# Where split weights lie in SBUF, modulo 256 bytes, against the activations they multiply

## The chip, the cores and the metric

The kernel runs on one core of a Trainium2 chip. Its engines are TensorE (PE: products, with weight loads shown as PEld), VectorE (DVE), ScalarE (ACT), GpSimd (POOL) and SyncE (SP, which issues the transfers). The metric is the time of one execution on the device in microseconds (us), the median of the runs. All operands of the engines lie in SBUF, 128 partitions of which each instruction uses the same byte range; "address" below is the byte offset in a partition.

## What is computed

Two transformer blocks on 256 tokens of width 1024, all in float32. The first is a layer with four attention branches, the second has two layers (a convolution module and a differential attention), each followed by attention to a memory of 256 tokens and a gated feed-forward. By far the most work is in dense products of activations with weight matrices:

```
h = rms_norm(x, norm_g) * (1.0 + scale) + shift            # first block
a_q, a_kv, ..., d_z = split(h @ w_in)                      # four attention branches
term_i = sigmoid(h @ w_merge[i]) * (y_i * silu(z_i) @ w_br[i])
x = x + gate * (sum(term_i) @ w_out)
...
for i in range(2):                                         # second block
    x = x + (conformer_conv or diff_attention)(rms_norm(x))
    q, k, v = rms_norm(x) @ w_q[i], mem @ w_k[i], mem @ w_v[i]
    x = x + softmax_attention(q, k, v) @ w_o[i]
    h = rms_norm(x)
    x = x + (silu(h @ w_gate[i]) * (h @ w_up[i])) @ w_down[i]     # 1024 x 2816, 2816 x 1024
```

## The kernel before

**Split products.** To keep float32 accuracy, most dense products are made of three products of a faster number type, float32r: each operand is split into a high part and a low part (the rest), and low x high, high x low and high x high are summed in PSUM. The activations are split once per stage into operands named H (normalised activations), mem (the memory), o_mem (attention output to the memory), hidden (the feed-forward's middle) and y_op (branch outputs). The weights come in chunks of 4 row tiles by 512 columns (1 MB). SyncE loads a chunk into one of four slots w_raw; ACT copies it, rounded, into one of three slots w_high (L562); DVE writes the difference into the slot w_low of the same number (L572). The order of chunks is a fixed list, `weight_plan`, and every engine works through it.

**Three forms of product.** TensorE loads one operand of 128 x 128 as stationary (LDWEIGHTS) and streams the other past it (MATMUL). The load for the next product can run beside the current MATMUL.

- *Turned* (in `pe_block`, L638, items with a token tile t): 128 tokens of activations are stationary, up to 512 weight columns move. In the profile's names `product<-w_high,H 128x512`: the moving operand stands first, the stationary second.
- *Still* (in `pe_block`, L638, items FEATURES): 128 weight columns are stationary, 256 tokens of activations move. `product<-H,w_high 128x256`.
- *Apart* (`pe_apart`, L675 and L677, only in the feed-forward's gate and up): weights stationary too. The high weights meet both parts of the activations in one MATMUL of 2 x 256 columns, which puts their sums side by side; the low weights meet the high activations, 256 columns. Each tile is one such pair.

For the first two the products are issued as

```
for xs, ws in ((x.low, high), (x.high, low), (x.high, high)):
    ...
    mm = pe.eng.matmul(bank[:, off:off + wide], a, r, ...)
```

so that two products of three use w_high and one uses w_low. The long run of turned products on hidden is the feed-forward's down projection, those on mem are the memory's values (stationary mem) and keys (moving mem).

**Addresses.** `layout` gives out SBUF in order from one arena; `sb` takes the next bytes, `to_line` moves on to a multiple of LINE = 512 bytes, or to `past` bytes behind one. Adding up the sizes gives each tensor's start. All chunk rows and tiles step by multiples of 512 bytes (one chunk with rows of 396 numbers aside), so the start of a product's operand modulo 256 is that of its tensor:

| tensor | start modulo 256, before |
|---|---|
| H, y_op | 0 |
| w_raw, w_high, w_low (all slots) | 64 |
| hidden, mem | 64 |
| o_mem | 96 |
| w_first (first chunks), X, HN | 64 |
| common (identity and masks) | 0 |

The *distance* of a form is the start of the next stationary operand minus the start of the moving one, modulo 256. Before: turned on H and y_op 192, on o_mem 32, on hidden and mem 0; still on H 64, on mem 0; apart 64 for both of the pair.

Some products are not split but plain float32 (the convolution's first product, L2452; transposes, scores): they show twice in the profile, as two passes of each. L2452 has whole_conv (start 0) moving and w_raw (64) stationary; L2499 has conv_out moving and mean_of stationary, distance 224.

Of the kernel before, what the change touches and what calls it, by code (L numbers as in the profile page):

```python
# [20 lines left out]
NH = 4  # L21
BW = NH * HD
# [7 lines left out]
FF = 2816  # L30
FT = FF // P
CK, CN = 4, 512
LINE = 512
RMS_EPS, LN_EPS = 1e-6, 1e-5
# [12 lines left out]
W_A_Q, W_A_KV, W_A_G, W_A_Z = 0, 256, 640, 652  # L47
# [46 lines left out]

def chunks(w, tiles, cols):

    view = w.rearrange("(k p) n -> p k n", p=P)
    return [([(view[:, f:min(f + CK, tiles), c:c + n], n) for c, n in cols], min(CK, tiles - f), None) for f in range(0, tiles, CK)]

# [17 lines left out]
def weight_plan(w):  # L117

    plan = []

    def add(m, *blocks, tiles=KT):
        for cols in blocks:
            plan.extend(chunks(m, tiles, cols))

# [5 lines left out]

    def even(m, tiles=KT):
        add(m, *[[(c, CN)] for c in range(0, D, CN)], tiles=tiles)
# [6 lines left out]
    add(w_in, [(W_B_Q, 384)], [(W_B_V, 384)])  # L139
    add(w_in, [(W_A_KV + 3 * HD, HD), (W_A_KV + 5 * HD, HD + 3 * NH + BW)], [(W_A_Q, BW + 3 * HD), (W_A_KV + 4 * HD, HD)])  # L140
# [9 lines left out]
    add(w["mem_w_k_2"][0], [(CN, CN)])  # L150

# [6 lines left out]
    def memory(layer):  # L158
        even(w["mem_w_k_2"][layer])
        even(w["mem_w_v_2"][layer])  # L160

    def memory_use(layer):
        even(w["mem_w_q_2"][layer])
        square(w["mem_w_o_2"][layer])

    def feed(layer):
        g, u, d = w["ffn_w_gate_2"][layer], w["ffn_w_up_2"][layer], w["ffn_w_down_2"][layer]
        for f in range(2):
            plan.extend(chunks(m, KT, [(0, CN)])[f] for m in (g, u))
        for c in range(CN, FF - CN + 1, CN):  # L170
            add(g, [(c, CN)])
            add(u, [(c, CN)])
        c = FF // CN * CN
        gv, uv = (m.rearrange("(k p) n -> p k n", p=P) for m in (g, u))
        for f in range(0, KT, CK):
            plan.append(([(gv[:, f:f + CK, c:FF], FF - c), (uv[:, f:f + CK, c:FF], FF - c)], CK, None))
        even(d, tiles=FT)
# [101 lines left out]
class Kernel:  # L279
# [3 lines left out]
    def __init__(self, nc, ctx, w, out):  # L283
        self.nc, self.ctx, self.w, self.out = nc, ctx, w, out
        self.told, self.sems, self.dry = {}, {}, True
        self.plan = weight_plan(w)
        self.split = [i for i, (_, _, into) in enumerate(self.plan) if into is None or into[0] == "whole"]
        self.whole_weights = {into: i for i, (_, _, into) in enumerate(self.plan) if into}
        self.in_raw = [i for i, (_, _, into) in enumerate(self.plan) if into is None or into[0] != "whole"]
# [17 lines left out]

    def to_line(self, past=0):

        self.at += (past - self.at) % LINE  # L310

# [8 lines left out]
    def stat(self, name, n):  # L320
        if name not in self.st:
            self.stat_at += n
            assert self.stat_at <= 728, self.stat_at
            self.st[name] = self.stats[:, self.stat_at - n:self.stat_at]
        return self.st[name]

    def tell(self, event, at):
# [31 lines left out]
    def layout(self):  # L359
# [10 lines left out]
            ops[name] for name in ("first", "merged", "conv", "ln", "kv", "q", "att"))  # L370
        self.H_mem, self.H_ffn = ([ops[f"{name}{layer}"] for layer in range(2)] for name in ("mem", "ffn"))
        self.common = self.sb("common", [P, COMMON_W])
        self.ident, self.ones, self.causal, self.invfreq, self.half = (
            self.common[:, at:at + n] for at, n in (COMMON[name] for name in ("ident", "ones", "causal", "invfreq", "half")))
        self.w_raw = [self.sb(f"w_raw{i}", [P, CK * CN]) for i in range(self.N_RAW)]
        self.w_first = [self.sb(f"w_first{i}", [P, CK * CN], at=self.at + 4 * CK * CN * i) for i in range(self.N_SPLIT)]
        self.w_high = [self.sb(f"w_high{i}", [P, CK * CN], F32R) for i in range(self.N_SPLIT)]
        self.w_low = [self.sb(f"w_low{i}", [P, CK * CN], F32R) for i in range(self.N_SPLIT)]
        self.X, self.HN = self.sb("X", [P, NT, D]), self.sb("HN", [P, NT, D])
        self.gains_at = self.at  # L380
        self.gains = [self.sb(f"gain{i}", [P, D]) for i in range(2)]
        self.stats, self.stat_at, self.st = self.sb("stats", [P, 728]), 0, {}
        self.vector_rows = self.sb("vector_rows", [N_VECTOR_ROWS, P])
# [15 lines left out]
        self.layout_branches()  # L399
        self.limit = self.top - 8 * KT * S  # L400
        self.mem_op = Operand("mem", self.pair("mem", KT, at=self.limit))
# [15 lines left out]
    def layout_branches(self):  # L417
# [14 lines left out]
        self.z = {b: self.sb("z_" + b, two) for b in "cd"}  # L432
        self.z["b"], self.gates_z = self.z["d"], self.sb("gates_z_a", [P, NT, 3 * NH + BW])
        self.gates, self.z["a"] = self.gates_z[:, :, 0:3 * NH], self.gates_z[:, :, 3 * NH:]
# [7 lines left out]
        self.part, self.sink = self.v_c[:, 0, :], self.sb("sink_row", [P, NH])  # L442

    def layout_second(self):
# [102 lines left out]
def raw_of(k, i):  # L547
    return chunk_view(k, k.w_raw[k.raw_at[i] % k.N_RAW], i)


def chunk_view(k, t, i):
    pieces, nk, _ = k.plan[i]
    n = sum(n for _, n in pieces)
    return t[:, 0:nk * n].rearrange("p (k n) -> p k n", k=nk)


def act_split(k, n):

    if n < len(k.split):
        i, j = k.split[n], n % k.N_SPLIT  # L560
        k.act.wait_ge(("weights", i), ("multiplied", n - k.N_SPLIT) if n >= k.N_SPLIT else None)
        k.act.eng.activation(chunk_view(k, k.w_high[j], i), raw_of(k, i), ACT.Copy).then_inc(  # L562
            *k.act.tells("weights_high", ("weights high", i)))


def vec_split(k, n, gate=True):

    if n < len(k.split):
        i, j = k.split[n], n % k.N_SPLIT
        raw, high, low = raw_of(k, i), chunk_view(k, k.w_high[j], i), chunk_view(k, k.w_low[j], i)  # L570
        k.vec.wait_ge(("weights high", i), ("weights", i), ("multiplied", n - k.N_SPLIT) if n >= k.N_SPLIT else None)
        k.vec.eng.tensor_tensor(low, raw, high.bitcast(F32), ALU.subtract).then_inc(*k.vec.tells("weights_low", ("weights low", i)))  # L572
        if gate and i + 1 < len(k.plan) and k.plan[i + 1][2] and k.plan[i + 1][2][0] == "gate":
            vec_modulation(k, *k.plan[i + 1][2])
# [36 lines left out]
def pe_block(k, key, x, tiles, items, order=None, inside={}, early={}):  # L611
# [47 lines left out]
def pe_apart(k, key, ring, x):  # L659
# [5 lines left out]
    for step, first in enumerate(range(0, KT, CK)):  # L665
        i = pe.chunk
        pe.chunk += 1
        high, low = (chunk_view(k, t[i % k.N_SPLIT], k.split[i]) for t in (k.w_high, k.w_low))
        pe.wait_ge(("weights low", k.split[i]), x.ready(step))
# [2480 lines left out]
def sp_program(k):  # L3150
# [3 lines left out]
    for i, (pieces, _, into) in enumerate(k.plan):  # L3154
        at = 0
        if into == ("first", 0, CK):
            sp.eng.dma_start(k.X[:, :, :], w["x"][0].rearrange("(t p) n -> p t n", p=P)).then_inc(*k.landed("load_x", "x loaded"))
        if into and into[0] == "whole":
            n = k.split.index(i)
# [65 lines left out]
```

## Time and profile before

| | |
|---|---|
| median of 3 runs | 1131.63 us (1131.33 to 1131.89) |
| profiled execution | 1130.84 us |
| its span, first to last instruction | 1129.5 us |
| TensorE busy | 1099.9 us (97%) |
| DVE, ACT, POOL busy | 759.2, 548.7, 49.2 us |
| granted TensorE clock, mean | 0.999 |

Two things help in reading it. A product's row in the profile ends when its results are out, so the rows of neighbouring products overlap by some 160 ns: the distance between their starts is the time that one adds to the run, and the x of a window counts the rows that are open at its edges too. And the busy time of an engine is a union, so a run of products without a pause shows as fully busy whatever the distance between their starts.

### The profile page before, as it was taken

What the parts mean: (1) busy time and instruction counts of PE and PEld (TensorE: products, weight loads), DVE (VectorE), ACT (ScalarE), POOL (GpSimd) and SP (SyncE); (2) the same over time, 40 slices, a digit from 0 to 9 for tenths busy, and PEclk for the clock granted to TensorE, in tenths of its full rate; (3) what the DMA queues carried; (4) which work ended last, traced back from release to release, by engine and by line L of the source; (5) the groups of instructions that cost most, each with busy time, mean ns of one, the idle gap of its engine ahead of it and who ended that gap; (6) DMA issues with size and microseconds to landing.
All of it is one profiled execution on the core that took longest, in us unless ns stands there. A gap on an engine that the chain in (4) does not pass through costs nothing.

```text
span 1129.5 us, 15034 instructions
## 1 busy us (share of the span) xinstructions
PE 1099.9 (97%) x6141; PEld 947.7 (84%) x6141; DVE 759.2 (67%) x1049; ACT 548.7 (49%) x782; POOL 49.2 (4%) x82
## 2 busy tenths in 40 slices
PE   3999999999999999999999999999999999999997
PEld 3689978787898888988988988788988989888986
DVE  4637776865679998555687855556967545778743
ACT  2347644344451446555434444556664546444442
POOL 3021000000010000000000000000011000000000
PEclk9999999999999999999999999999999999999999
DMA  9965454755655404534655555544444436555450
GB/s 330 357 184 171 128 192 149 270 172 167 222 166 157 149 1 172 199 114 126 187 180 184 188 204 188 179 173 150 149 150 162 138 114 203 187 186 187 146 189 38
DMA packets 118359, 195.08 MB, mean 173 GB/s; under 512 B 6298, under 2 KB 39218, under 8 KB 118289
## 3 DMA queue, kind: packets, MB, share of 16 engines
q1 hardware_dynamic: 115728, 187.51, 50.0%
q0 software_dynamic: 2560, 6.60, 2.2%
q8 instruction: 48, 0.79, 0.3%
q14 instruction: 23, 0.18, 0.0%
HBM read 193.04 MB, written 1.05 MB: 172 GB/s over the span
## 4 chain that ended last, share of the span: by engine, by line
PE 90%; DVE 4%; ACT 3%; DMA 1%; issue 1%; POOL 1%; SPq 0%; ACTq 0%; DVEq 0%; POOLq 0%
PE product L638 55%; PE small L675 5%; PE product L675 5%; PE product L2452 5%; PE product L677 3%; PE small L677 3%; PE small L2476 2%; PE product L940 2%; ACT w_high L562 1%; PE small L785 1%; PE small L2017 1%; DMA w_raw<-in_w_ada 1%; PE small L700 1%; DVE w_low L572 1%; PE small L1387 1%
## 5 line engine op out<-in xcount | busy, mean ns | idle before, releaser
L572 DVE TENSOR_TENSOR w_low<-w_raw,w_high 128x2048 fp32r<-128x2048 f32 (+3 forms) x160 | 349.9, 2190 | 178.3 <-ACT w_high L562 176.7
L562 ACT ACTIVATE w_high<-w_raw 128x2048 fp32r<-128x2048 f32 (+3 forms) x160 | 292.5, 1832 | 184.1 <-PE product L638 148.4
L638 PE MATMUL product<-w_high,H 128*128 128x512 f32 (+2 forms) x736 | 240.5, 394 | 0.2 <-DVE w_low L572 0.2
L638 PEld LDWEIGHTS product<-w_high,H 128*128 128x128 f32 x736 | 138.0, 188 | 29.5 <-issue 2.2
L638 PE MATMUL product<-H,w_high 128*128 128x256 f32 x816 | 149.7, 282 | 0.2 <-ACT queries_keys L1034 0.2
L638 PE MATMUL product<-w_low,H 128*128 128x512 f32 (+2 forms) x368 | 142.9, 388 | 0.0
L638 PEld LDWEIGHTS product<-H,w_high 128*128 128x128 f32 x816 | 126.8, 189 | 2.2 <-issue 1.3
L638 PE MATMUL product<-H,w_low 128*128 128x256 f32 x408 | 114.2, 280 | 0.0
L675 PE MATMUL small<-H,w_high 128*128 128x512 f32 x256 | 90.8, 397 | 0.0
L675 PE MATMUL product<-H,w_high 128*128 128x512 f32 x256 | 90.8, 397 | 0.0
L638 PEld LDWEIGHTS product<-w_low,H 128*128 128x128 f32 x368 | 69.3, 188 | 12.2 <-issue 0.2
L638 PEld LDWEIGHTS product<-H,w_low 128*128 128x128 f32 x408 | 76.7, 188 | 0.3
L2620 DVE SCALAR_TENSOR_TENSOR conv_out<-conv_in,taps,conv_out 128x256 f32<-128x256 f32 x179 | 73.9, 477 | 0.9
L677 PE MATMUL product<-H,w_low 128*128 128x256 f32 x256 | 71.9, 281 | 0.0
L677 PE MATMUL small<-H,w_low 128*128 128x256 f32 x256 | 71.9, 281 | 0.0
L638 PE MATMUL product<-w_high,hidden_low 128*128 128x512 f32 x176 | 68.6, 390 | 0.0
L638 PE MATMUL product<-w_high,hidden_high 128*128 128x512 f32 x176 | 68.5, 389 | 0.0
L638 PE MATMUL product<-w_low,hidden_high 128*128 128x512 f32 x176 | 68.5, 389 | 0.0
L675 PEld LDWEIGHTS small<-H,w_high 128*128 128x128 f32 x256 | 48.1, 188 | 11.9
L675 PEld LDWEIGHTS product<-H,w_high 128*128 128x128 f32 x256 | 48.1, 188 | 11.7
L2452 PE MATMUL product<-whole_conv,w_raw 128*128 128x256 f32 x256 | 55.5, 379 | 0.0
L2452 PEld LDWEIGHTS product<-whole_conv,w_raw 128*128 128x128 f32 x256 | 48.6, 190 | 6.6
(394 smaller groups left out, 1735.8 us busy)
## 6 DMA issues: line engine op xcount, KB each, us to landing
w_raw<-in_ffn_w_gate SPq DMA_DIRECT2D x20, 1024.0 KB, 5.1
w_raw<-in_ffn_w_up SPq DMA_DIRECT2D x20, 1024.0 KB, 5.1
w_raw<-in_ffn_w_down SPq DMA_DIRECT2D x20, 1024.0 KB, 5.1
w_raw<-in_w_merge SPq DMA_DIRECT2D x16, 1024.0 KB, 5.1
w_raw<-in_w_ada SPq DMA_DIRECT2D x16, 512.0 KB, 9.9
w_raw<-in_mem_w_k SPq DMA_DIRECT2D x8, 1024.0 KB, 5.1
w_raw<-in_mem_w_v SPq DMA_DIRECT2D x8, 1024.0 KB, 5.0
w_raw<-in_conv_w_pw SPq DMA_DIRECT2D x16, 512.0 KB, 5.3
```

The lines of the kernel that those rows point to most:

```text
L562: k.act.eng.activation(chunk_view(k, k.w_high[j], i), raw_of(k, i), ACT.Copy).then_inc(*k.act.tells("weights_high", ("weights high", i)))
L572: k.vec.eng.tensor_tensor(low, raw, high.bitcast(F32), ALU.subtract).then_inc(*k.vec.tells("weights_low", ("weights low", i)))
L638: mm = pe.eng.matmul(bank[:, off:off + wide], a, r, start=b not in started, stop=True, skip_group_check=True)
L675: pe.eng.matmul(bank[:, :].rearrange("p (i n) -> p i n", n=S), high[:, j, column], x.parts[:, :, first + j, :], start=first + j == 0, stop ...
L677: mm = pe.eng.matmul(bank[:, 0:S], low[:, j, column], x.high[:, first + j, :], start=False, stop=True, skip_group_check=True)
L700: tr = k.pe.eng.transpose(bank[:, i * P:(i + 1) * P], src[:, c:c + P], k.ident)
L785: tr = k.pe.eng.transpose(bank[:, j * S + t * P:j * S + (t + 1) * P], k.X[:, t, c:c + P], k.ident)
L940: mm = pe.eng.matmul(bank[:, off:off + wide], a, r, start=(name, b) not in begun, stop=True, skip_group_check=True)
L1387: mm = pe.eng.matmul(scores[:, i * nk:(i + 1) * nk], q[:, h, t * P:(t + 1) * P], kk_of(h)[:, 0:nk], start=i == 0, stop=True, skip_group_ch ...
L2452: mm = pe.eng.matmul(bank[:, half * S:(half + 1) * S], raw[:, kt, half * P:(half + 1) * P], k.whole_conv[:, kt, :], start=kt + half == 0, ...
L2476: mm = pe.eng.matmul(bank[:, 0:S], slot[:, i, :], k.conv_in[:, f, tap:tap + S], start=tap in (0, VEC_TAPS) and i == 0, stop=tap == TAPS - 1)
L2620: V.eng.scalar_tensor_tensor(y[:, f, :], src, wt, y[:, f, :], ALU.mult, ALU.add).then_inc(*V.tells("taps_vec", ("conv out", f)))
```

## The change

The slots get room for an offset, and each chunk of the plan gets a kind: "turned", "still" or "apart". The kind says at which offset (in numbers of 4 bytes) its high part and its low part are written and read. The slots themselves now start 32 bytes (w_high) or 64 bytes (w_low) ahead of a multiple of 256. The other operands are put on multiples of 256, and `common` moves behind the gains. The former block of statistics is split into rooms between the slots (and one behind `common`), which fill the bytes ahead of each slot. No instruction is added, dropped or moved: the order on each engine is the same.

| | modulo 256 before | after |
|---|---|---|
| H, y_op, hidden, mem, o_mem | 0, 0, 64, 64, 96 | 0 |
| w_raw | 64 | 0 |
| w_first | 64 | 224 |
| high part: turned, still, apart | 64, 64, 64 | 0, 224, 224 |
| low part: turned, still, apart | 64, 64, 64 | 0, 224, 208 |

The distances after: turned 0 for all operands; still 224 for H and mem; apart 208 when the load of the low part runs beside the 512 columns, 224 when the load of the high part runs beside the 256.

```diff
-LINE = 512
+LINE = 256
+HIGH_ROOM, LOW_ROOM = 8, 16
+HIGH_AT = {"turned": 8, "still": 0, "apart": 0}
+LOW_AT = {"turned": 16, "still": 8, "apart": 4}
...
-def chunks(w, tiles, cols):
+def chunks(w, tiles, cols, kind="turned"):
...
-    add(w_in, [(W_C_Q, 512)], [(W_C_V, 512)])
+    add(w_in, [(W_C_Q, 512)], kind="still")
+    add(w_in, [(W_C_V, 512)])
...
-    add(w["mem_w_k_2"][0], [(0, CN)])
+    add(w["mem_w_k_2"][0], [(0, CN)], kind="still")
...
     def memory(layer):
-        even(w["mem_w_k_2"][layer])
+        even(w["mem_w_k_2"][layer], kind="still")
         even(w["mem_w_v_2"][layer])
 
     def memory_use(layer):
-        even(w["mem_w_q_2"][layer])
+        even(w["mem_w_q_2"][layer], kind="still")
         square(w["mem_w_o_2"][layer])
...
         for c in range(CN, FF - CN + 1, CN):
-            add(g, [(c, CN)])
-            add(u, [(c, CN)])
+            add(g, [(c, CN)], kind="apart")
+            add(u, [(c, CN)], kind="apart")
...
+    def room(self, n):
+
+        self.rooms.append(self.sb(f"stats{len(self.rooms)}", [P, n]))
+        self.used.append(0)
...
+        self.w_raw = [self.sb(f"w_raw{i}", [P, CK * CN]) for i in range(self.N_RAW)]
+        self.w_high, self.w_low, self.w_first, self.rooms, self.used, self.st = [], [], [], [], [], {}
+        for slots, name, more in ((self.w_high, "w_high", HIGH_ROOM), (self.w_low, "w_low", LOW_ROOM)):
+            for i in range(self.N_SPLIT):
+                self.room(LINE // 4 - more)
+                if slots is self.w_high:
+                    self.w_first.append(self.sb(f"w_first{i}", [P, CK * CN], at=self.at))
+                slots.append(self.sb(f"{name}{i}", [P, CK * CN + more], F32R))
...
-        self.w_high = [self.sb(f"w_high{i}", [P, CK * CN], F32R) for i in range(self.N_SPLIT)]
-        self.w_low = [self.sb(f"w_low{i}", [P, CK * CN], F32R) for i in range(self.N_SPLIT)]
...
-        self.to_line(LINE * 3 // 16)
+        self.to_line()
         o = self.pair("o_mem", KT)
...
-        self.to_line(LINE * 5 // 8)
+        self.to_line()
         hidden = self.pair("hidden", FT)
...
+def parts_of(k, i, j):
+
+    kind = k.plan[i][2][0]
+    return [chunk_view(k, t[j][:, at[kind]:], i) for t, at in ((k.w_high, HIGH_AT), (k.w_low, LOW_AT))]
...
-        k.act.eng.activation(chunk_view(k, k.w_high[j], i), raw_of(k, i), ACT.Copy).then_inc(
+        k.act.eng.activation(parts_of(k, i, j)[0], raw_of(k, i), ACT.Copy).then_inc(
...
-        raw, high, low = raw_of(k, i), chunk_view(k, k.w_high[j], i), chunk_view(k, k.w_low[j], i)
+        raw, (high, low) = raw_of(k, i), parts_of(k, i, j)
...
-        high, low = (chunk_view(k, t[i % k.N_SPLIT], k.split[i]) for t in (k.w_high, k.w_low))
+        high, low = parts_of(k, k.split[i], i % k.N_SPLIT)
```

The last pair of lines occurs twice, in `pe_block` and in `pe_apart`. The chunks of kind "still" are those whose products have the items FEATURES (queries and keys of branches c, b and a, the memory's keys and queries, the first and the last chunks of gate and up); all others are "turned".

## Rows read from the trace of the kernel before

**Rows 1.** The page: busy time by engine; the chain that ended last, by engine.

```profile
PE 1099.9 (97%) x6141; PEld 947.7 (84%) x6141; DVE 759.2 (67%) x1049; ACT 548.7 (49%) x782; POOL 49.2 (4%) x82
...
PE 90%; DVE 4%; ACT 3%; DMA 1%; issue 1%; POOL 1%; SPq 0%; ACTq 0%; DVEq 0%; POOLq 0%
```

**Rows 2.** Windows: length; busy (x rows) of PE, PEld, DVE, ACT, POOL; PEclk; DMA.

```profile
294.80:316.50 21.70, 21.70 (x96) 17.80 (x95) 13.04 (x10) 11.18 (x12) 0.00 (x0) 1.00 0.60 194
513.80:523.20 9.40, 9.40 (x42) 7.54 (x42) 4.27 (x4) 3.93 (x3) 0.00 (x0) 1.00 0.39 124
653.20:688.20 35.00, 35.00 (x156) 28.94 (x155) 17.16 (x12) 14.36 (x13) 0.00 (x0) 1.00 0.52 180
468.70:482.40 13.70, 13.70 (x118) 13.70 (x118) 7.08 (x9) 8.29 (x11) 1.08 (x3) 1.00 0.46 153
486.60:491.25 4.65, 4.65 (x44) 4.65 (x43) 3.16 (x7) 3.01 (x5) 0.00 (x0) 1.00 0.06 22
317.90:326.40 8.50, 8.50 (x73) 8.50 (x73) 8.15 (x20) 5.31 (x14) 1.91 (x2) 1.00 0.41 117
551.50:641.50 90.00, 90.00 (x511) 78.23 (x510) 72.31 (x91) 42.69 (x37) 0.00 (x0) 1.00 0.57 187
```

**Rows 3.** TensorE's timeline, first and last row of each (start us, us, what).

```profile
294.59 0.39 PE L638 MATMUL product<-w_high,H 128*128 128x512 f32 x1
...
316.33 0.39 PE L638 MATMUL product<-w_high,H 128*128 128x512 f32 x1
...
513.63 0.39 PE L638 MATMUL product<-w_high,o_mem_low 128*128 128x512 f32 x1
...
523.19 0.39 PE L638 MATMUL product<-w_high,o_mem_high 128*128 128x512 f32 x1
...
653.00 0.39 PE L638 MATMUL product<-w_high,hidden_low 128*128 128x512 f32 x1
...
688.17 0.39 PE L638 MATMUL product<-w_high,hidden_high 128*128 128x512 f32 x1
...
468.53 0.28 PE L638 MATMUL product<-H,w_low 128*128 128x256 f32 x1
...
482.31 0.28 PE L638 MATMUL product<-H,w_low 128*128 128x256 f32 x1
...
486.35 0.28 PE L638 MATMUL product<-H,w_high 128*128 128x256 f32 x1
...
491.23 0.28 PE L638 MATMUL product<-H,w_low 128*128 128x256 f32 x1
...
317.73 0.28 PE L638 MATMUL product<-mem_low,w_high 128*128 128x256 f32 x1
...
326.37 0.28 PE L638 MATMUL product<-mem_low,w_high 128*128 128x256 f32 x1
...
551.25 0.39 PE L675 MATMUL product<-H,w_high 128*128 128x512 f32 x1
...
641.34 0.40 PE L675 MATMUL small<-H,w_high 128*128 128x512 f32 x1
```

**Rows 4.** Groups by line and shape: plain float32 products (busy us, mean ns; idle).

```profile
L2452 PE MATMUL product<-whole_conv,w_raw 128*128 128x256 f32 x256 | 55.5, 379 | 0.0
...
L2499 PE MATMUL small<-conv_out,mean_of 128*128 128x256 f32 x16 | 3.6, 379 | 0.0
```

**Rows 5.** The same view: split products of each form, for their numbers.

```profile
L638 PE MATMUL product<-w_high,H 128*128 128x512 f32 x672 | 221.5, 398 | 0.0
L638 PE MATMUL product<-H,w_high 128*128 128x256 f32 x816 | 149.7, 282 | 0.2 <-ACT queries_keys L1034 0.2
...
L675 PE MATMUL product<-H,w_high 128*128 128x512 f32 x256 | 90.8, 397 | 0.0
...
L638 PE MATMUL product<-mem_high,w_high 128*128 128x256 f32 x128 | 36.4, 284 | 0.0
...
L638 PE MATMUL product<-w_high,o_mem_high 128*128 128x512 f32 x64 | 26.0, 407 | 0.0
```

More of the change, by code:

```diff
@@ L92 @@
 QUARTERS = KT // 2
-def chunks(w, tiles, cols):
+def chunks(w, tiles, cols, kind="turned"):
     view = w.rearrange("(k p) n -> p k n", p=P)
-    return [([(view[:, f:min(f + CK, tiles), c:c + n], n) for c, n in cols], min(CK, tiles - f), None) for f in range(0, tiles, CK)]
+    return [([(view[:, f:min(f + CK, tiles), c:c + n], n) for c, n in cols], min(CK, tiles - f), (kind,)) for f in range(0, tiles, CK)]
 def first_modulation(ada, q):
@@ L119, in weight_plan, with add @@
     plan = []
-    def add(m, *blocks, tiles=KT):
+    def add(m, *blocks, tiles=KT, kind="turned"):
         for cols in blocks:
-            plan.extend(chunks(m, tiles, cols))
+            plan.extend(chunks(m, tiles, cols, kind))
     def square(m):
@@ L129, in square, with even @@
                 plan.append(chunks(m, KT, [(c, CN)])[f // CK])
-    def even(m, tiles=KT):
-        add(m, *[[(c, CN)] for c in range(0, D, CN)], tiles=tiles)
+    def even(m, tiles=KT, kind="turned"):
+        add(m, *[[(c, CN)] for c in range(0, D, CN)], tiles=tiles, kind=kind)
     ada, w_in = w["w_ada"][0], w["w_in"][0]
@@ L136, in weight_plan @@
         plan.extend(first_modulation(ada, q) + first_weights(w_in, q))
-    add(w_in, [(W_C_Q, 512)], [(W_C_V, 512)])
+    add(w_in, [(W_C_Q, 512)], kind="still")
+    add(w_in, [(W_C_V, 512)])
     gate = [chunk for n in range(2) for chunk in gate_modulation(ada, n)]
-    add(w_in, [(W_B_Q, 384)], [(W_B_V, 384)])
-    add(w_in, [(W_A_KV + 3 * HD, HD), (W_A_KV + 5 * HD, HD + 3 * NH + BW)], [(W_A_Q, BW + 3 * HD), (W_A_KV + 4 * HD, HD)])
+    add(w_in, [(W_B_Q, 384)], kind="still")
+    add(w_in, [(W_B_V, 384)], [(W_A_KV + 3 * HD, HD), (W_A_KV + 5 * HD, HD + 3 * NH + BW)])
+    add(w_in, [(W_A_Q, BW + 3 * HD), (W_A_KV + 4 * HD, HD)], kind="still")
     for i in ORDER:
@@ L147, in weight_plan @@
                 plan.append(gate.pop(0))
-    add(w["mem_w_k_2"][0], [(0, CN)])
+    add(w["mem_w_k_2"][0], [(0, CN)], kind="still")
     square(w["w_out"][0])
-    add(w["mem_w_k_2"][0], [(CN, CN)])
+    add(w["mem_w_k_2"][0], [(CN, CN)], kind="still")
     pw1 = w["conv_w_pw1_2"][0].rearrange("(k p) n -> p k n", p=P)
@@ L168, in feed @@
         for f in range(2):
-            plan.extend(chunks(m, KT, [(0, CN)])[f] for m in (g, u))
+            plan.extend(chunks(m, KT, [(0, CN)], "still")[f] for m in (g, u))
         for c in range(CN, FF - CN + 1, CN):
-            add(g, [(c, CN)])
-            add(u, [(c, CN)])
+            add(g, [(c, CN)], kind="apart")
+            add(u, [(c, CN)], kind="apart")
         c = FF // CN * CN
@@ L175, in feed @@
         for f in range(0, KT, CK):
-            plan.append(([(gv[:, f:f + CK, c:FF], FF - c), (uv[:, f:f + CK, c:FF], FF - c)], CK, None))
+            plan.append(([(gv[:, f:f + CK, c:FF], FF - c), (uv[:, f:f + CK, c:FF], FF - c)], CK, ("still",)))
         even(d, tiles=FT)
@@ L286, in __init__ @@
         self.plan = weight_plan(w)
-        self.split = [i for i, (_, _, into) in enumerate(self.plan) if into is None or into[0] == "whole"]
-        self.whole_weights = {into: i for i, (_, _, into) in enumerate(self.plan) if into}
-        self.in_raw = [i for i, (_, _, into) in enumerate(self.plan) if into is None or into[0] != "whole"]
+        self.split = [i for i, (_, _, into) in enumerate(self.plan) if into[0] in HIGH_AT or into[0] == "whole"]
+        self.whole_weights = {into: i for i, (_, _, into) in enumerate(self.plan) if into[0] not in HIGH_AT}
+        self.in_raw = [i for i, (_, _, into) in enumerate(self.plan) if into[0] != "whole"]
         self.raw_at = {i: n for n, i in enumerate(self.in_raw)}
@@ L306, in sb, with to_line @@
         return self.nc.alloc_sbuf_tensor_at(name, list(shape), dt, offset=at)
-    def to_line(self, past=0):
-        self.at += (past - self.at) % LINE
+    def to_line(self):
+        self.at += -self.at % LINE
     def pair(self, name, tiles, n=S, at=None):
@@ L321, in stat @@
         if name not in self.st:
-            self.stat_at += n
-            assert self.stat_at <= 728, self.stat_at
-            self.st[name] = self.stats[:, self.stat_at - n:self.stat_at]
+            i = next(i for i, room in enumerate(self.rooms) if self.used[i] + n <= room.shape[1])
+            self.st[name] = self.rooms[i][:, self.used[i]:self.used[i] + n]
+            self.used[i] += n
         return self.st[name]
+    def room(self, n):
+        self.rooms.append(self.sb(f"stats{len(self.rooms)}", [P, n]))
+        self.used.append(0)
     def tell(self, event, at):
@@ L371, in layout @@
         self.H_mem, self.H_ffn = ([ops[f"{name}{layer}"] for layer in range(2)] for name in ("mem", "ffn"))
+        self.w_raw = [self.sb(f"w_raw{i}", [P, CK * CN]) for i in range(self.N_RAW)]
[6 more added lines that the diff above has]
+                slots.append(self.sb(f"{name}{i}", [P, CK * CN + more], F32R))
+        self.X, self.HN = self.sb("X", [P, NT, D]), self.sb("HN", [P, NT, D])
+        self.gains_at = self.at
+        self.gains = [self.sb(f"gain{i}", [P, D]) for i in range(2)]
         self.common = self.sb("common", [P, COMMON_W])
@@ L374, in layout @@
             self.common[:, at:at + n] for at, n in (COMMON[name] for name in ("ident", "ones", "causal", "invfreq", "half")))
-        self.w_raw = [self.sb(f"w_raw{i}", [P, CK * CN]) for i in range(self.N_RAW)]
-        self.w_first = [self.sb(f"w_first{i}", [P, CK * CN], at=self.at + 4 * CK * CN * i) for i in range(self.N_SPLIT)]
-        self.w_high = [self.sb(f"w_high{i}", [P, CK * CN], F32R) for i in range(self.N_SPLIT)]
-        self.w_low = [self.sb(f"w_low{i}", [P, CK * CN], F32R) for i in range(self.N_SPLIT)]
[L379 to L382, printed above, removed]
+        self.room(432)
         self.vector_rows = self.sb("vector_rows", [N_VECTOR_ROWS, P])
@@ L465, in layout_second @@
         self.at = after_junk
-        self.to_line(LINE * 5 // 8)
+        self.to_line()
         hidden = self.pair("hidden", FT)
@@ L667, in pe_apart @@
         pe.chunk += 1
-        high, low = (chunk_view(k, t[i % k.N_SPLIT], k.split[i]) for t in (k.w_high, k.w_low))
+        high, low = parts_of(k, k.split[i], i % k.N_SPLIT)
         pe.wait_ge(("weights low", k.split[i]), x.ready(step))
@@ L3157, in sp_program @@
             sp.eng.dma_start(k.X[:, :, :], w["x"][0].rearrange("(t p) n -> p t n", p=P)).then_inc(*k.landed("load_x", "x loaded"))
-        if into and into[0] == "whole":
+        if into[0] == "whole":
             n = k.split.index(i)
```

10 lines of the change are left out of this document (5 added, 5 removed).

## The prediction

> **What bounds the kernel now.** I read the page's shares first, then the chain that ended last, then single stretches of TensorE's timeline. TensorE is busy 1099.9 of 1129.5 us and the chain runs over it for 90% [rows 1]. The clock is at full speed in each stretch that I use (PEclk 1.00, the 2.4 GHz level [rows 2]), and in each of them TensorE is busy without a pause. So the time is the sum of the distances between the starts of neighbouring products, and a change that moves no instruction can act by shortening or lengthening these distances.
>
> They are not what the shape alone gives. In a run of one form the distance is (last start - first start) / (rows - 1), with the starts from the timeline [rows 3] and the number of rows in the same window from the x of its TensorE column [rows 2]:
>
> - activations stationary, 512 weight columns moving, operand H: 294.59 to 316.33, 96 rows: 21.74 / 95 = 228.8 ns;
> - the same with o_mem: 513.63 to 523.19, 42 rows: 233.2 ns;
> - the same with hidden: 653.00 to 688.17, 156 rows: 226.9 ns;
> - weights stationary, 256 columns of H moving, one run: 468.53 to 482.31, 118 rows: 117.8 ns; another: 486.35 to 491.23, 44 rows: 113.5 ns;
> - weights stationary, 256 columns of mem moving: 317.73 to 326.37, 73 rows: 120.0 ns;
> - pe_apart, a pair of 512 and 256 moving columns: 551.25 to 641.34, 511 rows, so 255 pairs: 353.3 ns. If the 256 columns take the 117.8 ns of the run above, 235.5 are left for the 512.
>
> Three turned runs of the same instruction differ only in where the stationary operand starts against the moving one, modulo 256 bytes: H 192, o_mem 32, hidden 0. The load of the next product's stationary operand (PEld) runs beside the current product, so two reads of SBUF go on at once, and I take their distance in address as what costs 226.9, 228.8 or 233.2. Plain fp32 products show no such thing: 256 of them at distance 64 take 55.5 us, 216 ns each, and at distance 224 a row lasts the same 379 ns [rows 4]. If the split products stream at twice that rate, as 512 columns in 226.9 ns suggest, they need 216 ns for 512 columns and 108 for 256. So 11 to 20 ns of each split product of 512 columns, and 5 to 12 of each of 256, is a cost over this pace. DVE's load does not explain it: the run at 117.8 ns has DVE busy 7.08 of 13.70 us (52%), the run at 113.5 ns 3.16 of 4.65 us (68%) [rows 2].
>
> **The change part by part.** Instructions, order, sizes and semaphores stay. What changes is the distance for each form:
>
> 1. Turned products on H: 192 becomes 0. There are 672 with w_high and, by the code, half as many with w_low, 1008 [rows 5]. The row with distance 0 is hidden, 226.9 ns. Gain 1008 x (228.8 - 226.9) = 1.9 us. Those on hidden, and the turned ones on mem, have distance 0 before and after: nothing.
> 2. Turned products on o_mem: 32 becomes 0; 3 x 64 of them [rows 5]. 192 x (233.2 - 226.9) = 1.2 us.
> 3. Weights stationary, H moving: 64 becomes 224; 816 with w_high, half as many with w_low, 1224 [rows 5]. No split product of before has distance 224, so this cost is unknown. From below: plain pace, 108 ns; from above: mem's 120.0 ns. The form itself keeps to either of two beats at distance 64 (117.8 or 113.5), so one distance can hold more than one beat. I take the lower beat, 113.5, from a present mean of about 115.65 (an estimate: both beats in equal shares). 1224 x 2.15 = 2.6 us. Ends: 1224 x 7.65 = 9.4 us gained, 1224 x 4.35 = 5.3 us lost.
> 4. Weights stationary, mem moving: 0 becomes 224; 3 x 128 [rows 5]. 120.0 to the same 113.5: 384 x 6.5 = 2.5 us. Ends: 384 x 12 = 4.6 us, and nothing.
> 5. pe_apart: the load of w_low beside the 512 columns goes from 64 to 208, the load of w_high beside the 256 columns from 64 to 224. There are 2 x 256 pairs [rows 5]. I take the best row of each width, 226.9 + 113.5 = 340.4: 512 x 12.9 = 6.6 us. Ends: 216 + 108 gives 512 x 29.3 = 15.0 us; the worst rows, 235.5 + 120.0, lose 512 x 2.2 = 1.1 us.
> 6. All else that moves (common, X, HN, rings, statistics in gaps between slots, raw slots from 64 to 0): plain products do not react [rows 4]. The splits on ACT and DVE read and write the same sizes; they lie behind TensorE. In the pe_apart stretch DVE is busy 72.31 of 90.00 us and ACT 42.69 [rows 2]; shortened by 512 / 2 x 12.9 ns = 3.3 us that stretch still leaves DVE 14 us. DVE would be late next, after another 14 us. Transfers matter where TensorE waits for them, and its whole idle time is 29.6 us [rows 1]; 5% of that either way would be 1.5 us. I take none.
>
> Sum: 1.9 + 1.2 + 2.6 + 2.5 + 6.6 = 14.8 us, all on the path since TensorE never waits in these stretches. The profiled execution took 1130.84 us, 1.3 us more than its span; 1129.5 - 14.8 + 1.3 = 1116.0. The median of the three runs stands 0.8 us above the profiled execution, so 1116.8 us, rounded to 1117. With the ends of 3 to 5 it is 1099 (gains 3.1 + 9.4 + 4.6 + 15.0) and 1135 (losses 5.3 + 1.1 against gains of 3.1).
>
> A rule speaks against all this. The rows give 226.9, 228.8 and 233.2 ns for one instruction at three distances [rows 2, 3]. The Trainium skill says otherwise: "TensorE: Matmul & The Clock Gate", Part 2, states that TensorE has two independent SBUF read ports and that loading the next weights takes no read bandwidth from the running matmul, and "SBUF — State Buffer", Who interferes with whom, that TensorE never waits on anyone. By that rule the distances would not matter and the time would stay at 1131.6 us; the trace disagrees by up to 6.3 ns a product.
>
> **The rivals.**
>
> - *Only the known distances pay.* Steps 1 and 2 are read from rows, 3 to 5 are not. If distances 224 and 208 cost on average what 64 and 0 cost, 3.1 us remain: 1128.5 us. For it: three of the five terms are borrowed from other forms. Against it: the rows spread over 113.5 to 120.0 for one width, so a new distance seldom costs the same. With half of each it is 1122 to 1127.
> - *No change.* Something other than distance, such as which products alternate, sets the beats: 1131.6 us. For it: the two beats of H at one distance show that address is not all. Against it: H, o_mem and hidden have the same instruction, the same neighbours and three beats.
> - *Slower.* An operand that does not start on a multiple of 64 bytes costs more. Of the stationary operands in long turned runs o_mem alone (start 96) is off such a multiple, and it has the slowest turned beat, 6.3 ns over hidden. The change puts the stationary weights of steps 3 to 5 at 224 and 208, off it too. If each of these products pays 6.3 ns, (1224 + 384 + 1024) x 6.3 = 16.6 us against gains of 3.1: 1145 us. It decides from 3.1 us / 2632 = 1.2 ns per product upward. Against it: pe_apart pays some 19 ns over the plain pace with both operands on multiples of 64, so being off such a multiple is not what the largest cost needs.
>
> **How the numbers follow.** The forecast with its own range, 1107 to 1122, has 0.54; a gain beyond it 0.04; part of the gain (1122 to 1129.4) 0.20; no change 0.10; slower 0.12. About 0.2% (2.3 us) is what a measurement of this kernel can tell from no change. So faster 0.78, same 0.10, slower 0.12. The range 1107 to 1133 leaves out the larger gain and the slower case, 0.16. It is asymmetric because the likeliest case sits below and the partial ones fill the way up to no change.
>
> **What would show it.** In the changed profile the runs on H, o_mem and hidden should all have 226.9 ns (steps 1, 2); any other value for o_mem shows that distance modulo 256 is not the rule. The runs with weights stationary should keep one beat near 113.5, for H and mem alike (3, 4); a pair in pe_apart should take about 340 ns (5), so that the stretch of 90.09 us becomes 86.8. TensorE's idle time should stay near 29.6 us, and the plain products at 379 ns a row. The prediction is wrong if the still and apart beats lie at or above 117.8 and 353, or if TensorE begins to wait for w_low.

## The result, and the profile after

| | before | after |
|---|---|---|
| median | 1131.48 us (4 runs, 1131.26 to 1131.89) | 1125.15 us (4 runs, 1124.89 to 1125.82) |
| profiled execution, its span | 1130.84, 1129.5 us | 1125.82, 1124.5 us |
| TensorE busy | 1099.9 us | 1094.6 us |

The ratio is 0.9945, 95% interval 0.9927 to 0.9962: faster, by 6.3 us where 14.5 were forecast. 1125.15 lies in the range of 1107 to 1133, and within the rival that gave half of each unknown term (1122 to 1127). That it falls into this rival is chance: the three unknown terms did not give half each (see below).

The page of after, answering to [rows 1]:

```profile
PE 1094.6 (97%) x6141; PEld 947.2 (84%) x6141; DVE 759.0 (67%) x1049; ACT 548.0 (49%) x782; POOL 49.2 (4%) x82
...
PE 90%; DVE 4%; ACT 3%; DMA 1%; issue 1%; POOL 1%; SPq 0%; ACTq 0%; DVEq 0%; POOLq 0%
```

The bound is the same: TensorE's busy time fell by 5.3 us, and the chain still runs over it for 90%. The windows of the same stretches, in the order and with the columns of [rows 2]:

```profile
295.00:316.60 21.60, 21.60 (x96) 17.80 (x96) 13.04 (x10) 11.18 (x12) 0.00 (x0) 1.00 0.59 197
513.65:522.90 9.25, 9.25 (x42) 7.65 (x41) 4.27 (x4) 3.99 (x3) 0.00 (x0) 1.00 0.39 126
651.20:686.30 35.10, 35.10 (x156) 29.04 (x156) 18.28 (x12) 14.94 (x14) 0.00 (x0) 1.00 0.56 191
468.55:482.28 13.73, 13.73 (x120) 13.73 (x119) 7.15 (x9) 8.34 (x11) 1.08 (x3) 1.00 0.43 154
485.95:491.33 5.38, 5.38 (x48) 5.38 (x48) 3.87 (x7) 3.43 (x7) 0.00 (x0) 1.00 0.12 45
317.70:326.68 8.98, 8.98 (x78) 8.81 (x76) 8.64 (x21) 5.80 (x14) 2.10 (x3) 1.00 0.39 114
551.25:639.60 88.35, 88.35 (x511) 77.82 (x511) 71.71 (x90) 41.45 (x37) 0.00 (x0) 1.00 0.57 184
```

TensorE's timeline, the first and the last row of each of these stretches, as in [rows 3]:

```profile
294.83 0.39 PE L659 MATMUL product<-w_high,H 128*128 128x512 f32 x1
...
316.40 0.39 PE L659 MATMUL product<-w_high,H 128*128 128x512 f32 x1
...
513.45 0.40 PE L659 MATMUL product<-w_high,o_mem_low 128*128 128x512 f32 x1
...
522.75 0.39 PE L659 MATMUL product<-w_high,o_mem_high 128*128 128x512 f32 x1
...
651.02 0.40 PE L659 MATMUL product<-w_high,hidden_low 128*128 128x512 f32 x1
...
686.17 0.39 PE L659 MATMUL product<-w_high,hidden_high 128*128 128x512 f32 x1
...
468.23 0.36 PE L659 MATMUL product<-H,w_high 128*128 128x256 f32 x1
468.44 0.28 PE L659 MATMUL product<-H,w_low 128*128 128x256 f32 x1
...
482.20 0.28 PE L659 MATMUL product<-H,w_high 128*128 128x256 f32 x1
...
485.89 0.28 PE L659 MATMUL product<-H,w_low 128*128 128x256 f32 x1
...
491.26 0.28 PE L659 MATMUL product<-H,w_high 128*128 128x256 f32 x1
...
317.45 0.28 PE L659 MATMUL product<-mem_low,w_high 128*128 128x256 f32 x1
...
326.44 0.27 PE L659 MATMUL product<-mem_high,w_high 128*128 128x256 f32 x1
...
551.06 0.39 PE L696 MATMUL product<-H,w_high 128*128 128x512 f32 x1
...
639.47 0.39 PE L696 MATMUL small<-H,w_high 128*128 128x512 f32 x1
```

Read as before, (last start - first start) / (rows - 1): turned on H 21.57 / 95 = 227.1 ns (was 228.8), on o_mem 9.30 / 41 = 226.8 (233.2), on hidden 35.15 / 155 = 226.8 (226.9). Still on H from its second row 13.76 / 118 = 116.6 (117.8), the other run 5.37 / 46 = 116.7 (113.5); still on mem 8.99 / 77 = 116.8 (120.0). A pair in `pe_apart` 88.41 / 255 = 346.7 (353.3). A plain product lasts 379 ns as in [rows 4].

The same over the whole trace (sums worked out from all starts of the trace, which no single view shows): I add, for each form, the distances from each product's start to the next one's, whichever stretch it stands in (numbers of products as in [rows 5], both parts of each form). In us:

| form | products | before | after | difference | forecast |
|---|---|---|---|---|---|
| turned H, 512 columns | 1008 | 239.43 | 237.86 | -1.57 | -1.9 |
| turned o_mem | 192 | 46.41 | 45.64 | -0.77 | -1.2 |
| still H | 1224 | 146.04 | 146.74 | +0.70 | -2.6 |
| still mem | 384 | 47.65 | 46.93 | -0.72 | -2.5 |
| apart, both of the pair | 1024 | 180.89 | 177.50 | -3.39 | -6.6 |
| not split | 1397 | 251.15 | 252.07 | +0.92 | 0 |

With turned hidden, mem, y_op and the narrow ones (-0.1 in all) that is -4.9 us, the 5.0 by which the spans differ. The other 1.3 us of the 6.3 are how the two profiled executions stand to their medians: 0.6 below before, 0.7 above after.

Of the +0.92, 0.8 lie in the first block's plain products on `w_first`, near the start of the kernel (before, then after):

```profile
L940 PE MATMUL product<-HN,w_first 128*128 128x256 f32 x64 | 16.8, 413 | 1.2 <-ACT HN L954 1.2
```

```profile
L961 PE MATMUL product<-HN,w_first 128*128 128x256 f32 x64 | 17.7, 428 | 1.2 <-ACT HN L975 1.2
```

I count it as spread: the second profile of the changed kernel (experiment 8) has 17.0 us in this row, with the same addresses. The longest wait of TensorE, for gain at the start, is 8.0 us before and 8.6 after, but the wait just ahead of it, for cond_rows, goes from 4.2 to 3.6: the two give nothing together.

### The profile page after: what moved, and what is told of

The parts are those of the page before. It is cut to its first block, busy times and chain, and to the rows that moved or that the text cites. A ratio compares the mean times of both kernels' runs of the same rounds, so it can differ in the third digit from the quotient of the medians.

```text
span 1124.5 us, 15034 instructions
## 1 busy us (share of the span) xinstructions
PE 1094.6 (97%) x6141; PEld 947.2 (84%) x6141; DVE 759.0 (67%) x1049; ACT 548.0 (49%) x782; POOL 49.2 (4%) x82
## 4 chain that ended last, share of the span: by engine, by line
PE 90%; DVE 4%; ACT 3%; DMA 1%; issue 1%; POOL 1%; SPq 0%; ACTq 0%; DVEq 0%; POOLq 0%
PE product L659 55%; PE product L696 5%; PE small L696 5%; PE product L2473 5%; PE product L698 3%; PE small L698 3%; PE small L2497 2%; PE product L961 2%; ACT w_high L583 1%; PE small L806 1%; PE small L2038 1%; DMA w_raw<-in_w_ada 1%; PE small L721 1%; DVE w_low L593 1%; PE small L1408 1%
## 5 line engine op out<-in xcount | busy, mean ns | idle before, releaser
L659 PEld LDWEIGHTS product<-w_low,H 128*128 128x128 f32 x368 | 69.3, 188 | 11.7 <-issue 0.2
L2473 PE MATMUL product<-whole_conv,w_raw 128*128 128x256 f32 x256 | 55.5, 379 | 0.0
```

The source lines that it names most:

```text
L659: mm = pe.eng.matmul(bank[:, off:off + wide], a, r, start=b not in started, stop=True, skip_group_check=True)
L2473: mm = pe.eng.matmul(bank[:, half * S:(half + 1) * S], raw[:, kt, half * P:(half + 1) * P], k.whole_conv[:, kt, :], start=kt + half == 0, ...
```

## Experiments

Each kernel is the changed one with the edit shown; unless said otherwise all products remain. A time of a single run tells little here, and is given beside the trace on which the reading rests.

**1. Maps of the distance, steps of 16 bytes** (two kernels; the other one has + 2 for + 0 and the slots 64 bytes later). Both kinds of slots start at 0, 64 and 128 modulo 256, and the offset moves on every third chunk, so one trace holds many distances.

```diff
-HIGH_ROOM, LOW_ROOM = 8, 16
+HIGH_ROOM, LOW_ROOM = 16, 16
...
+    n = k.split.index(i) // 3 + 0
+    high, low = n % 5, (2 * n + n // 5 if k.plan[i][2][0] == "apart" else n) % 5
+    return [chunk_view(k, t[j][:, 4 * at:], i) for t, at in ((k.w_high, high), (k.w_low, low))]
```

> All work is done; only the offset of each chunk in its slot differs from chunk to chunk: steps of 16 bytes from 0 to 192 modulo 256, activations at 0. The beat (distance between starts of products) is read for each form and distance from this one profile. If distance rules: each form has its own curve over the distance, the known points come back (still 113.5 or 117.8 ns at 64, turned 226.9 at 0 and 228.8 at 192, apart 235.5 beside the 512 columns at 64), with points between 112 and 124 ns for 256 columns and 224 and 240 ns for 512. If being off a multiple of 64 bytes is what costs: 0, 64, 128 and 192 are the four fast points of every form, and all others stand some 6 ns above. If neither matters, one beat for each form, within 1 ns. The whole time is not compared.

> As the map from 0 to 192, with the slots 64 bytes on and the offsets dealt to other chunks, so that the distances from 64 to 256 are covered and those from 64 to 192 are read a second time from other chunks. If distance rules: the shared distances give the same beats within 1 ns, still at 224 gives 116.7, apart at 208 gives 230 beside the 512 columns, as in the changed kernel. If the beat belongs to the chunk or to what runs on the other engines, the shared distances differ by more than 2 ns.

They took 1137.03 and 1138.09 us. Mean distance between starts by distance in address, ns (short runs of a chunk, with their first products, but without the gaps of over 250 ns for 512 columns and over 130 for 256):

| address | 0 | 16 | 32 | 64 | 112 | 144 | 192 | 208 | 224 | 240 |
|---|---|---|---|---|---|---|---|---|---|---|
| turned, 512 | 228.5 | 235.0 | 233.4 | 233.2 | 233.2 | 230.0 | 229.7 | 232.4 | 232.9 | 231.6 |
| still, 256 | 119.3 | 118.3 | 118.2 | 117.8 | 119.8 | 119.1 | 117.7 | 116.9 | 116.9 | 118.9 |

Where both kernels have a distance, at other places in the program, most agree within 0.3 ns (the worst differ by 0.9). At 32 the maps give 233.4 with H stationary on a multiple of 256 and the moving weights at 224; before, o_mem at 96 and the weights at 64 gave 233.2. At 0, both operands on 64 (hidden before) or both on 0 (after) give 226.9 and 226.8. So, where it could be told apart, it is the distance that counts and not where either operand starts; in the maps themselves the activations always start at 0. The rival on multiples of 64 falls: turned at 64, with both operands on such multiples, costs 233.2, and the best still values are at 208 and 224, off them. The alternative to the forecast is visible too: no still distance of these maps comes to 113.5.

**2. The same in steps of 4 bytes**, distances 192 to 256 and 0 to 64 (two kernels, with + 5 and slots at 192, and with + 0 and slots at 0).

```diff
+    n = k.split.index(i) + 0
+    high, low = n % 17, (3 * n + 1 if k.plan[i][2][0] == "apart" else n) % 17
+    return [chunk_view(k, t[j][:, at:], i) for t, at in ((k.w_high, high), (k.w_low, low))]
```

> All work is done; the weights of each chunk lie at an offset of its own, in steps of 4 bytes from 192 to 256 modulo 256, activations at 0. So still products run at distances 192 to 256 and turned ones at 0 to 64. If the beat follows the distance in lines of 16 bytes, four neighbouring offsets share a beat: still 116.7 from 208 to 236, 117.8 from 192 to 204, and turned 226.7 at 0 to 12 (or at 0 alone). If it is finer, the beats move between the multiples of 16, and some distance may lie under 116.5 (still) or 226.7 (turned). The whole time is not compared.

> As the fine map from 192 to 256 with weights at 0 to 64: still at distances 0 to 64, turned at 192 to 256. In lines of 16 bytes: still 120 at 0 to 12 and 118 from 16 on, with 113.3 possible only near 64; turned 228.7 at 192, about 233 at 208 to 236 and 231.5 at 240 to 252. Finer: other values between.

1139.38 and 1138.33 us. Turned: 0 has 226.7 to 228 in most chunks, 4 has 230.1, 8 has 232.8, 12 has 239.1, 16 has 235.5, 20 has 228.9; on the other side 252 has 237.7, 248 has 232.9, 244 has 229.2. So 0 is a sharp minimum, and the 16-byte map had skipped the worst values. One run on H at distance 12, its window and its first and last row:

```profile
296.30:301.60 5.30, 5.30 (x24) 4.19 (x23) 2.59 (x3) 3.94 (x5) 0.00 (x0) 1.00 0.60 197
```

```profile
296.00 0.40 PE L660 MATMUL product<-w_high,H 128*128 128x512 f32 x1
...
301.52 0.40 PE L660 MATMUL product<-w_high,H 128*128 128x512 f32 x1
```

5.52 / 23 = 240.0 ns, where the same instruction on H has 227.1 at distance 0.

Still: 52 has 113.3 at the end of its long runs (mean 114.9), 64 and 192 have 113.3 to 113.5 in some chunks and 117.8 in others, 12 has 117.0, 28 has one run at 117.1 and one at 133.3. The latter, its window and its first and last row:

```profile
480.30:486.30 6.00, 6.00 (x47) 6.00 (x46) 2.29 (x1) 4.17 (x4) 0.00 (x0) 1.00 0.43 165
```

```profile
480.10 0.30 PE L660 MATMUL product<-H,w_high 128*128 128x256 f32 x1
...
486.24 0.30 PE L660 MATMUL product<-H,w_low 128*128 128x256 f32 x1
```

6.14 / 46 = 133.5 ns at PEclk 1.00: 18% more than the same instruction at 113.3. DVE is busy 2.29 of 6.00 us (38%), ACT 4.17 (70%), the DMA share is 0.43; the run at 113.7 in experiment 7 has 52%, 62% and 0.45, so the loads of the other engines and of the transfers differ little, and not all in one direction.

In `pe_apart` 34 combinations of the two distances occur; eight take 346.2 to 347.1 a pair on average, the others 347.5 to 366.7, and none comes to 340.4. Within a pair the two shares trade: with the low part at 212 and the high part at 220 the 512 columns take 226.7 and the 256 take 120.0; with 60 and 64 it is 233.4 and 113.3. Both sum to about 346.7.

**3. The new layout with the distances of before.** Every tensor lies where the change puts it or near it, but slots and operands keep the old distances.

```diff
-HIGH_ROOM, LOW_ROOM = 8, 16
-HIGH_AT = {"turned": 8, "still": 0, "apart": 0}
-LOW_AT = {"turned": 16, "still": 8, "apart": 4}
+HIGH_ROOM, LOW_ROOM = 0, 0
+HIGH_AT = {"turned": 0, "still": 0, "apart": 0}
+LOW_AT = {"turned": 0, "still": 0, "apart": 0}
...
+        self.at += 96
...
+        self.at += 64
```

> The changed kernel's order of tensors in SBUF, but every distance of before: weights at 64, hidden and mem at 64, o_mem at 96, H at 0. If distances are the whole of it: 1131.5 us, within 0.7 of the kernel before. If the moved tensors (common, statistics, raw slots, X) cost or gain something, the time is off by that: the changed profile has some 0.9 us more in plain products and the start, so 1132.4 us would be the reading for it.

1130.35 us (11 runs), ratio to before 0.999 (0.9982 to 0.9999). All split forms keep their sums within 0.1 us except still H: 145.23 us, 0.8 less. There the two beats remain, 113.3 and 117.8, and other runs than before take the lower one: about 620 distances between starts are at most 115 ns, about 445 before. So moving tensors without changing distances can change which of two beats a run falls into, worth 0.8 us here. Whether that is the 1.2 us by which the medians differ is not shown: in the two profiles it is offset by 0.9 us more in products that are not split, most of it at the start, and the interval ends at 0.9999.

**4. Turned distances alone**: turned 0, the other forms as before; the slots start on multiples of 256.

```diff
-HIGH_AT = {"turned": 8, "still": 0, "apart": 0}
-LOW_AT = {"turned": 16, "still": 8, "apart": 4}
+HIGH_AT = {"turned": 0, "still": 16, "apart": 16, "memory": 0}
+LOW_AT = {"turned": 0, "still": 16, "apart": 16, "memory": 0}
```

(The chunks of the memory's keys get the kind "memory" here and in 5 and 7.)

> The changed kernel with only the turned products at their new distance 0; still and apart products keep the distances of before (64, mem 0). If distance rules: H, o_mem and y_op run at 226.7 ns and the time falls by 2.4 us to 1129.1; the other 4 us of the change's gain are missing. If the turned gain is what the change brings altogether: 1125.2. If turned products do not count: 1131.5.

1128.15 us (6 runs), ratio 0.9972 (0.996 to 0.9984). Turned H -1.48, o_mem -0.83, y_op -0.09: 2.4 us together, what the whole change shows in these rows. Still H stands at 145.69 (-0.35), the pair at 353.3. So the turned forms bring by themselves what they bring in the whole change. The median of before beside these runs is 1131.54; of the 3.4 us, the 1.0 left over is in part still H, and the rest is not explained.

**5. What picks the beat of a still run.** In kernel 4, mem_keys and the tensors laid behind it, q_mem among them, are moved by 160 bytes. No split product reads any of them; those of the scores on the memory (mem_keys, q_mem) come directly ahead of one run of still H in each layer.

```diff
+        self.at += 160
         self.mem_keys, self.mem_values
```

> The kernel turned_alone (still at distance 64) with one difference: mem_keys and q_mem, the operands of the plain products (scores to the memory) ahead of the second run of still products, start at 160 modulo 256 instead of 0, as in the kernel before. If the beat at distance 64 (113.3 or 117.8) is set by how a run is entered: the two runs of 48 that follow those products go from 117.8 to 113.3, all other runs keep their beat. If it is set by the work on other engines or by chance: they stay at 117.8, or other runs change too. Whole time 1127.7 against 1128.15 then, less than a run can tell.

1127.65 us, one run. Kernel 4, window and first and last row of that run:

```profile
484.90:490.14 5.24, 5.24 (x47) 5.24 (x46) 3.75 (x7) 3.23 (x7) 0.00 (x0) 1.00 0.11 43
```

```profile
484.64 0.28 PE L659 MATMUL product<-H,w_low 128*128 128x256 f32 x1
...
490.06 0.28 PE L659 MATMUL product<-H,w_high 128*128 128x256 f32 x1
```

The same run with the operands ahead of it moved:

```profile
484.95:490.00 5.05, 5.05 (x47) 5.05 (x46) 3.56 (x7) 3.24 (x7) 0.00 (x0) 1.00 0.12 47
```

```profile
484.70 0.28 PE L660 MATMUL product<-H,w_low 128*128 128x256 f32 x1
...
489.91 0.28 PE L660 MATMUL product<-H,w_high 128*128 128x256 f32 x1
```

5.42 / 46 = 117.8 ns became 5.21 / 46 = 113.3 for 46 products in a row. The same happened to the run behind the second layer's scores (892.9 us), and no other run of 16 or more changed its beat. The other kernels agree: before, with mem_keys and q_mem at 160 modulo 256, and in kernel 3, with both at 224, these two runs have 113.3; in kernel 4, with both at 0, 117.8. So at distance 64 the addresses of the products ahead of a run can decide between two beats, and the run then keeps its beat. At 224 the runs of 16 or more settle at 116.7, but for three at 117.8; only the 0.7 us of still mem, which left 120.0, is a gain.

**6. Apart at 0 and 224.** A map of experiment 1 had shown 344.6 for this combination, in a stretch of 16 pairs.

```diff
-LOW_AT = {"turned": 16, "still": 8, "apart": 4}
+LOW_AT = {"turned": 16, "still": 8, "apart": 16}
```

> The changed kernel with the low part of the apart chunks at 0 instead of 208 (high stays at 224). In the map one chunk with this pair of starts took 226.5 + 118.1 = 344.6 ns a pair, against 346.7 for 208 and 224. If the two distances of a pair act one by one: the 512 columns take 226.7 at 0, the 256 columns keep 116.7, 343.4 together. If a pair settles as a whole on multiples of some 3.3 ns: 343.3 or 346.7. If the map's chunk was only on its way to its beat: 349 to 353.

1131.85 us, one run at a mean granted clock of 0.994. The pair did not keep the map's beat. Window and first and last row of the first stretch:

```profile
553.90:644.00 90.10, 90.10 (x511) 78.19 (x510) 72.24 (x91) 42.71 (x37) 0.00 (x0) 1.00 0.56 187
```

```profile
553.70 0.40 PE L696 MATMUL product<-H,w_high 128*128 128x512 f32 x1
...
643.79 0.40 PE L696 MATMUL small<-H,w_high 128*128 128x512 f32 x1
```

90.09 / 255 = 353.3 ns, at PEclk 1.00. The stretch of the map (the kernel with + 2) with the same two distances, its window, and its first and last product of 512 columns:

```profile
606.40:611.40 5.00, 5.00 (x31) 4.45 (x30) 4.32 (x5) 2.56 (x3) 0.00 (x0) 1.00 0.44 136
```

```profile
606.17 0.39 PE L697 MATMUL product<-H,w_high 128*128 128x512 f32 x1
...
611.34 0.39 PE L697 MATMUL product<-H,w_high 128*128 128x512 f32 x1
```

5.17 / 15 = 344.7 ns. It was not on its way to 353.3: its pairs go through a cycle of about 347, 342 and 344 ns up to the last, while the long run has 353 from its first pair on. So a pair has two beats at one combination, too. The map's stretch follows other pairs, the long run follows still products; that this is what picks the beat is likely after experiment 5, but not shown for pairs.

**7. Still at 52**, the best distance of experiment 2, with apart at 4 and 0.

```diff
-HIGH_AT = {"turned": 8, "still": 0, "apart": 0}
-LOW_AT = {"turned": 16, "still": 8, "apart": 4}
+HIGH_AT = {"turned": 0, "still": 13, "apart": 0, "memory": 13}
+LOW_AT = {"turned": 0, "still": 13, "apart": 1, "memory": 13}
```

> The changed kernel with the weights of still products at 52 modulo 256 instead of 224, for H and mem, and the apart pair at 4 (low) and 0 (high) instead of 208 and 224; turned stays at 0. In the fine map four entries into distance 52 all ended at 113.3 ns after some 8 to 12 products, and the pair 4 and 0 took 346.6 ns in two chunks. If distance 52 leads to the lower beat from every entry: still runs settle at 113.3, H and mem together gain about 4.3 us on the change (1190 x 3.4 + 369 x 4 ns less some 1.2 us of settling), apart stays, 1120.9 us. If 52 has a second beat as 64 has: some runs stay at 117 to 120 and the time lies between 1122 and 1125.5. If apart at 4 and 0 falls back to 353.3 a pair, as 0 and 224 did when run at length: 3.4 us of the gain are lost.

1121.71 us (5 runs, 1121.32 to 1123.04), ratio to before 0.9916 (0.9902 to 0.9929): it beats both kernels. Still H 144.24 and mem 46.12 us, 1.8 and 1.5 less than before, turned and apart as after the change. Two runs, on H and on mem:

```profile
468.85:482.00 13.15, 13.15 (x118) 13.15 (x117) 6.86 (x9) 8.21 (x11) 1.08 (x3) 1.00 0.45 159
317.22:326.85 9.63, 9.63 (x83) 9.63 (x81) 9.25 (x22) 6.47 (x14) 2.18 (x3) 1.00 0.38 110
```

```profile
468.59 0.28 PE L659 MATMUL product<-H,w_low 128*128 128x256 f32 x1
...
481.89 0.28 PE L659 MATMUL product<-H,w_low 128*128 128x256 f32 x1
...
316.96 0.29 PE L659 MATMUL product<-mem_high,w_low 128*128 128x256 f32 x1
...
326.81 0.28 PE L659 MATMUL product<-mem_high,w_high 128*128 128x256 f32 x1
```

13.30 / 117 = 113.7 ns on H: the run starts near 120 and is at 113.3 after some ten products. 9.85 / 82 = 120.1 on mem, for the whole run. The first still run of the kernel has a third value, 5.42 / 46 = 117.8 ns, counted from its second row:

```profile
58.50:63.90 5.40, 5.40 (x48) 5.40 (x47) 3.26 (x5) 2.22 (x3) 5.38 (x8) 1.00 1.00 314
```

```profile
58.17 0.39 PE L659 MATMUL product<-H,w_high 128*128 128x256 f32 x1
58.39 0.28 PE L659 MATMUL product<-H,w_low 128*128 128x256 f32 x1
...
63.81 0.28 PE L659 MATMUL product<-H,w_high 128*128 128x256 f32 x1
```

So 52 has more than one beat as well, 113.3, 117.8 and 120.0, and a run that never reaches the lowest keeps a higher one.

**8. The changed kernel once more**, as it is, beside kernel 7.

> The changed kernel itself, timed beside the other on the same chip in the same rounds: 1125.2 us, 0.9945 of the kernel before; still runs all at 116.7, apart at 346.7 a pair. If the beats were set by chance at the start of an execution and not by addresses, runs of this profile would stand at other beats than in the first profile of the changed kernel.

1125.12 us (5 runs), ratio 0.995 (0.9937 to 0.9962). Its beats are those of the first profile: still 116.7, the pair 346.7, turned 226.7, and the same three still runs at 117.8. They are no chance of one execution.

## Why the prediction gave more than twice the gain

- **What bounds the kernel** was right: instructions unchanged, TensorE unbroken, and the time moved with the distances between starts. That these depend on the distance in address modulo 256 was right as well (experiments 1 to 4). What failed are the prices of the new distances, steps 3 to 5: 11.7 us forecast, 3.4 measured.
- **Steps 1 and 2** were right in their beats, 226.8 to 227.1 for H and o_mem. They gave 1.57 and 0.77 us for 1.9 and 1.2: the runs of 81 and 96 products on H each gain 1.7 to 2.2 ns a product, but the short runs of three or four, which begin with a distance of 314 to 340 ns, do not reach the beat and gain little or nothing. Multiplying a settled beat by all products of a form was the fault.
- **Step 3** failed: "I take the lower beat, 113.5". That was a beat of distance 64, put down as one that 224 could have; 224 has 116.7. With the old mean at 146.04 us / 1224 = 119.3 with all entries, the term of 2.6 us came out as a loss of 0.70: the runs that had 113.3 lost what those at 117.8 gained, and more.
- **Step 4** had the sign right and the size wrong by the same borrowed beat: 120.0 to 116.7, 0.72 us for 2.5.
- **Step 5**: "I take the best row of each width" added 226.9 and 113.5 to 340.4. The pair takes 346.7, half the gain (3.39 us for 6.6). Experiment 2 shows why the sum was no estimate: the two products of a pair trade against each other, and in none of the 34 combinations were both at their best.
- **Step 6** held where it spoke of hiding: DVE and ACT stay behind TensorE, plain products at 379 ns, TensorE idle 29.9 us after 29.6. But the length of a row does not show the distance between starts, so 379 ns at another address was no evidence that plain products do not react. This row is, since their distance went from 64 to 0 and 256 of them still take 55.5 us:

```profile
L2473 PE MATMUL product<-whole_conv,w_raw 128*128 128x256 f32 x256 | 55.5, 379 | 0.0
```

- **The rivals.** *Only the known distances pay* is the nearest: kernel 4, which has the gains of steps 1 and 2 alone, has 1128.15 where the rival gave 1128.5 (its turned products gain 2.4 us, where the rival had 3.1), and the change lies between it and the forecast. *No change* falls by kernel 4's interval, and with it the rule by which the distances would not matter. The Trainium skill ("TensorE: Matmul & The Clock Gate", Part 2) has loads of the next weights take no SBUF read bandwidth from the running matmul; here one instruction shows 226.7 to 239.1 ns by where the next load reads, so for split products the traces disagree with what the prediction took from it, that addresses would not matter. *Slower* by starts off multiples of 64 needed 1.2 ns a product; experiments 1 and 7 show such starts among the fastest.

What stays open is the mechanism. That the load and the stream meet in SBUF by address fits all runs but was not isolated; why one distance has two beats, and how the products ahead choose one, was shown only in its effect.

## What to carry to other kernels

Where products follow one another without a pause, read the distance between starts, not the busy time, and measure each form at each distance, in runs as long as the kernel's and behind the products that stand ahead of them there, before you price a layout: a beat seen at one address, for one form or behind other products did not carry over. Price a repeating group (a pair, a cycle of three) as one unit, since what one product saves the next may give back. Settle the distances last, on the final order of instructions, because what stands ahead of a run can pick its beat.

## What the runs showed that I had not expected

- The sensitivity is to 4 bytes: turned 226.7 at 0, 230.1 at 4, 239.1 at 12; still 113.3 at 52 and 133.3 at 28.
- A run can hold one of two or three beats at one distance for as long as it lasts: 113.3 or 117.8 at 64 and 192; 113.3, 117.8 or 120.0 at 52; for a pair 344.7 or 353.3 at 0 and 224. Moving operands that no product of the run uses switched 46 products (experiment 5).
- Many settled beats are multiples of 3.33 ns: 113.3, 116.7, 120.0, 133.3, 226.7, and for a pair 346.7 and 353.3. The 117.8 is such a multiple only over three products (353.3). Nothing here says why.
